# The last pair of experts: transfers in halves, the last down product by output columns, and the final products divided between VectorE and ScalarE

## The edit

The down transfer of expert 30 and the gate transfer of expert 31 are requested in two halves, each with its own semaphore, and the products that use them wait for each half. The last down product runs by output columns: the host lays its weights out so that the first two pieces hold columns 0 to 511; the array's two column halves take alternate blocks of the contraction, and the scatter adds them up in one full-height product for each bank. The first columns' result is copied and scattered during the second columns' product. The squares run after the second columns' copy, first columns first. VectorE multiplies the first columns by g_final before the inverse root is known; ScalarE multiplies them by the root, VectorE finishes the second columns. At the start, the second gate half of expert 2 is requested when the first gate product has ended, ahead of its biases, and the first expert's biases for gate and up are added together.

```diff
         w_down = [slot(4, 4, 4 * D), slot(5, 4, 4 * D)]
+        w_down_cols = [slot(4, DC, DC * 512), slot(5, DC, DC * 512)]
...
+        gained_y = v3(slots, TT, D, D)
...
-            refill(gate_full, 1, load_gate, 1, 0, 2)
+            refill(first_used, 2, load_gate, 1, 0, 2)
...
-            next_down(2 * more_pairs, E - 2)
-            next_gate(2 * one_less + 1, 1, E - 1)
+            for k, used, arrived in ((0, down_used, late_down), (1, down_full, down_loaded[1])):
+                refill(used, 2 * more_pairs, load_part, w_down[k], w_dn[E - 2, :, 4 * k * D:4 * (k + 1) * D], arrived)
+            for k, used, arrived in ((0, gate_used, late_gate), (1, gate_full, gate_loaded[1][1])):
+                refill(used, 2 * one_less + 2, load_part, w_gate[1][k], w_gu[E - 1, 0, :, 4 * k * D:4 * (k + 1) * D], arrived)
...
-                                 w_dn[E - 1, :, (4 * k + 2 * i) * D:(4 * k + 2 * i + 2) * D]).then_inc(last_down[k][i], 16)
+                                 A["w_down_last"][k, :, 2 * i * D:(2 * i + 2) * D]).then_inc(last_down[k][i], 16)
             load("g_final", gfin, A["g_final"].partition_broadcast(P))
-            for i in range(4):
-                t, at = i // 2, slice(i % 2 * 512, i % 2 * 512 + 512)
-                sp.wait_ge(out_ready, i + 1)
+            for t, n in ((0, 1), (0, 0), (1, 1), (1, 0)):
+                at = slice(n * 512, n * 512 + 512)
+                sp.wait_ge((first_out, out_ready)[n], t + 1)
                 sp.dma_start(out.rearrange("b (t p) d -> p (b t) d", p=P)[:, t, at], xn_v[:, t, at]).then_inc(stored, 16)
             sp.wait_ge(stored, 16 * 4)
...
+                mm.then_inc(first_used, 1)
                 pe.wait_ge(loaded["b_gu"], 16)
                 pe.wait_ge(first_chosen, 1)
-                bias(0, 0, bank_a, start=False).then_inc(gate_full, 1)
+                for n in range(2):
+                    for u, b in enumerate((bank_a, bank_b)):
+                        r = slice(32 * (2 * u + n), 32 * (2 * u + n) + 32)
+                        mm = nc.tensor.matmul(b[64 * n:64 * n + 64, :], chosen[r, 0, :], bgu[r, :],
+                                              start=(u == 1), stop=False, skip_group_check=True)
+                        if n == 1 and u == 0:
+                            mm.then_inc(gate_full, 1)
...
+            def last_scatter(n, t):
+
+                pe.wait_ge(last_res, n + 1)
+                nc.tensor.matmul(bank[Y_BANK[2 * t + n]][:, :], back[:, 1, t * P:(t + 1) * P], res[:, n, :],
+                                 start=False, stop=False, skip_group_check=True).then_inc(y_done, 1)
+
+            def last_rows(g):
+
+                for n, b in enumerate((bank_d, bank_a)):
+                    for i in range(DC):
+                        k, h, j = i // 4, i // 2 % 2, 2 * (i // 4) + i % 2
+                        if i % 4 == 0:
+                            if n == 0:
+                                pe.wait_ge(actT_ready, 2 * g + 1 + k)
+                            elif k == 1:
+                                last_scatter(0, 0)
+                            pe.wait_ge(last_down[n][k], 16)
+                        mm = nc.tensor.matmul(b[64 * (i % 2):64 * (i % 2) + 64, :], actT[:, j, h, :], w_down_cols[n][:, i, :],
+                                              start=(i < 2), stop=(i >= DC - 2), skip_group_check=True)
+                    mm.then_inc(last_full, 1)
+                last_scatter(0, 1)
+                for t in range(TT):
+                    last_scatter(1, t)
...
+                if late:
+                    loaded_by[2] = [late_down, down_loaded[1]]
+                if last:
+                    loaded_by[0] = [late_gate, gate_loaded[1][1]]
                 if first:
                     first_gate()
                     gate_rows()
                 else:
-                    projection(p, bank_a, w_gate[p], loaded_by[0], (by_pair, by_pair), gate_used, gate_full)
+                    projection(p, bank_a, w_gate[p], loaded_by[0], (16 if last else by_pair, by_pair), gate_used, gate_full)
...
-                if first:
-                    bias(1, p, bank_b)
...
-                arrived, counts = (last_down[0] + last_down[1], (16,) * 4) if last else ((turn_down, down_loaded[1]) if turn else loaded_by[2], (16 * (2 - p) if turn else by_expert, by_expert))
+                if last:
+                    last_rows(g)
+                    return
+                arrived, counts = ((turn_down, down_loaded[1]) if turn else loaded_by[2], (16 * (2 - p) if turn else 16 if late else by_expert, by_expert))
...
-            pe.wait_ge(res_ready, 2 * more_pairs + 2)
-            for t in range(TT):
-                scatter(1, t).then_inc(y_done, 1)
...
-                one_t = slice(t, t + 1)
-                dve.wait_ge(sumsq["h3"], 2 * t + 1)
-                link(V.tensor_scalar(h3_part[:, one_t], h3_ssq[:, 2 * t:2 * t + 1], 1.0 / D, EPS, ALU.mult, ALU.add))
-                dve.wait_ge(sumsq["h3"], 2 * t + 2)
-                V.scalar_tensor_tensor(out=rms[:, one_t], in0=h3_ssq[:, 2 * t + 1:2 * t + 2], scalar=1.0 / D,
-                                       in1=h3_part[:, one_t], op0=ALU.mult, op1=ALU.add).then_inc(meansq["h3"], 1)
+                dve.wait_ge(sumsq["h3"], t + 1)
+                V.tensor_tensor(gained_y[:, t, :], bank[Y_BANK[2 * t]][:, :], gfin[:, 0:512], ALU.mult).then_inc(y_gained, 1)
+                link(V.tensor_scalar(h3_part[:, t:t + 1], h3_ssq[:, 2 * t:2 * t + 1], 1.0 / D, EPS, ALU.mult, ALU.add))
+
+            def mean_of(t):
+
+                dve.wait_ge(sumsq["h3"], TT + t + 1)
+                V.scalar_tensor_tensor(out=rms[:, t:t + 1], in0=h3_ssq[:, 2 * t + 1:2 * t + 2], scalar=1.0 / D,
+                                       in1=h3_part[:, t:t + 1], op0=ALU.mult, op1=ALU.add).then_inc(meansq["h3"], 1)
+
+            def inverse_of(t):
+
                 dve.wait_ge(rooted["h3"], t + 1)
-                link(V.reciprocal(rstd[:, one_t], rms[:, one_t]))
-                for n in range(2):
-                    at = slice(n * 512, n * 512 + 512)
-                    V.scalar_tensor_tensor(out=xn_v[:, t, at], in0=bank[Y_BANK[2 * t + n]][:, :], scalar=rstd[:, one_t],
-                                           in1=gfin[:, at], op0=ALU.mult, op1=ALU.mult).then_inc(out_ready, 1)
+                link(V.reciprocal(rstd[:, t:t + 1], rms[:, t:t + 1]))
+                dve.sem_inc(inv_root["h3"], 1)
+
+            def second_columns(t):
+
+                V.scalar_tensor_tensor(out=xn_v[:, t, 512:1024], in0=bank[Y_BANK[2 * t + 1]][:, :], scalar=rstd[:, t:t + 1],
+                                       in1=gfin[:, 512:1024], op0=ALU.mult, op1=ALU.mult).then_inc(out_ready, 1)
+
+            mean_of(0)
+            inverse_of(0)
+            mean_of(1)
+            second_columns(0)
+            inverse_of(1)
+            second_columns(1)
...
                 if last:
-                    A_(warm, warm, ACT.Sqrt)
+                    return
...
-            for t in range(TT):
-                act.wait_ge(y_done, t + 1)
-                for n in range(2):
-                    i = 2 * t + n
-                    A_(junk3[:, i, :], bank[Y_BANK[i]][:, :], ACT.Square, accum_out=h3_ssq[:, i:i + 1]).then_inc(sumsq["h3"], 1)
+            A_(warm, warm, ACT.Sqrt)
+            act.wait_ge(last_full, 1)
+            A_(res[:, 0, :], bank[D_BANK][:, :], ACT.Copy).then_inc(last_res, 1)
+
+            def square_of(n, t):
+
+                act.wait_ge(y_done, 2 * n + t + 1)
+                i = 2 * t + n
+                A_(junk3[:, i, :], bank[Y_BANK[i]][:, :], ACT.Square, accum_out=h3_ssq[:, i:i + 1]).then_inc(sumsq["h3"], 1)
+
+            act.wait_ge(last_full, 2)
+            A_(res[:, 1, :], bank[A_BANK][:, :], ACT.Copy).then_inc(last_res, 1)
+            for n in range(2):
+                for t in range(TT):
+                    square_of(n, t)
+            for t in range(TT):
                 act.wait_ge(meansq["h3"], t + 1)
                 A_(rms[:, t:t + 1], rms[:, t:t + 1], ACT.Sqrt).then_inc(rooted["h3"], 1)
+            for t in range(TT):
+                act.wait_ge(y_gained, t + 1)
+                act.wait_ge(inv_root["h3"], t + 1)
+                A_(xn_v[:, t, 0:512], gained_y[:, t, :], ACT.Copy, scale=rstd[:, t:t + 1]).then_inc(first_out, 1)
...
+    a["w_down_last"] = np.asarray(given["w_down"]).reshape(E, 2, 2, 2, P, 2, 512)[E - 1].transpose(4, 3, 1, 0, 2, 5).reshape(2, P, 4 * D)
```

More of the change, by code:

```diff
@@ L311, in layer_kernel @@
         rooted = {n: sem("rooted_" + n) for n in "x mem lat o h1 h2 h3".split()}
-        inv_root = {n: sem("inv_root_" + n) for n in "x mem h1 h2".split()}
+        inv_root = {n: sem("inv_root_" + n) for n in "x mem h1 h2 h3".split()}
         normed = {n: sem("normed_" + n) for n in "lat h2".split()}
@@ L332, in layer_kernel @@
         first_used, first_back = sem("first_used"), sem("first_back")
-        turn_down, late_up = sem("turn_down"), sem("late_up")
```

(6 more changed lines are left out.)

## The program it belongs to

```python
def moe_ffn(a, w_router, b_router, w_gate_up, b_gate_up, w_down, b_down):
    ...
    y = jnp.zeros_like(t)
    for e in range(N_EXPERTS):
        gu = t @ w_gate_up[e] + b_gate_up[e]
        gate = jnp.minimum(gu[:, :D_EXPERT], SWIGLU_LIMIT)
        up = jnp.clip(gu[:, D_EXPERT:], -SWIGLU_LIMIT, SWIGLU_LIMIT)
        act = gate * jax.nn.sigmoid(SWIGLU_ALPHA * gate) * (up + 1.0)
        y = y + gates[:, e:e + 1] * (act @ w_down[e] + b_down[e])
    return y.reshape(b, s_len, d)
...
        h = h + moe_ffn(rmsnorm(h, g_ffn[l]), w_router[l], b_router[l], w_gate_up[l],
                        b_gate_up[l], w_down[l], b_down[l])
    return rmsnorm(h, g_final)
```

## Baseline

| what | before |
|---|---|
| median of 3 runs | 1131.26 us (1129.92 to 1131.43) |
| profiled execution, its own time | 1134.27 us |
| span of its profile | 1132.4 us |
| PE busy | 1088.3 us, 96% of the span |
| DVE, ACT busy | 248.5 us, 170.9 us |
| DMA, mean over the span | 384 GB/s |
| DMA, 1090 to 1095 us | 429 GB/s |
| DMA, 1120 to 1125 us | 0 GB/s |

### One profiled run, no edit

The page is one execution under the profiler, slowest core; times in us unless marked ns, Lnnn a source line. Parts: engine busy times, 40 slices in busy tenths (PEclk is TensorE's granted clock), DMA queues, the critical chain, the costliest instruction groups (busy, mean ns, idle before and its releaser), DMA issues.

```text
span 1132.4 us, 13295 instructions
## 1 busy us (share of the span) xinstructions
PE 1088.3 (96%) x5272; PEld 473.5 (42%) x5272; DVE 248.5 (22%) x710; ACT 170.9 (15%) x381; POOL 4.1 (0%) x11
## 2 busy tenths in 40 slices
PE   9999999999999999999999999999999999999987
PEld 5878747524343434343324243434343333333322
DVE  1336623411212112121212121211121211111112
ACT  1315514211111101010101010101010101010002
POOL 0000100000000000000000000000000000000000
PEclk9999999999999999999999999999999999999999
DMA  9456148599999999999999999999999999999994
GB/s 368 180 227 255 55 179 361 210 397 428 427 428 430 427 429 429 431 435 431 428 435 433 428 431 433 427 427 432 432 429 432 435 429 429 436 429 428 434 421 203
DMA packets 24495, 434.31 MB, mean 384 GB/s; under 512 B 2960, under 2 KB 3344, under 8 KB 6032
## 3 DMA queue, kind: packets, MB, share of 16 engines
q1 hardware_dynamic: 23888, 431.77, 89.7%
q10 hardware_dynamic: 576, 2.10, 0.5%
HBM read 432.81 MB, written 1.05 MB: 383 GB/s over the span
## 4 chain that ended last, share of the span: by engine, by line
PE 67%; DMA 29%; DVE 1%; issue 1%; SPq 1%; ACT 1%; DVEq 0%
PE bank L962 22%; PE bank L1091 17%; DMA gains_late<-in_w_gate_up 13%; DMA slots<-in_w_down 13%; PE bank L588 7%; PE bank L934 5%; DMA mid<-in_w_gate_up 3%; PE bank L735 2%; PE bank L975 2%; PE bank L622 2%; PE bank L577 1%; PE bank L952 1%; PE bank L833 1%; PE bank L811 1%; PE bank L611 1%
## 5 line engine op out<-in xcount | busy, mean ns | idle before, releaser
L1091 PE MATMUL bank<-slots,work 128*64 128x512 f32 x1024 | 233.6, 604 | 16.0 <-DMA slots<-in_w_down 11.1
L962 PE MATMUL bank<-slots,work 128*64 128x512 f32 x992 | 217.3, 594 | 6.0 <-DMA slots<-in_w_gate_up 6.0
L1091 PEld LDWEIGHTS bank<-slots,work 128*64 128x64 f32 x1024 | 71.6, 138 | 154.6 <-issue 135.1
L962 PEld LDWEIGHTS bank<-slots,work 128*64 128x64 f32 x992 | 71.2, 137 | 150.9 <-issue 150.9
L1520 DVE TENSOR_SCALAR work<-bank 128x512 f32<-128x512 f32 x32 | 22.1, 692 | 453.9 <-PE bank L962 450.2
L962 PE MATMUL bank<-mid,work 128*64 128x512 f32 x512 | 113.4, 595 | 5.0 <-DMA mid<-in_w_gate_up 5.0
L962 PE MATMUL bank<-gains_late,work 128*64 128x512 f32 x512 | 113.3, 595 | 2.8 <-DMA gains_late<-in_w_gate_up 2.8
L962 PEld LDWEIGHTS bank<-mid,work 128*64 128x64 f32 x512 | 35.3, 137 | 82.3 <-issue 72.9
L975 PE MATMUL bank<-work 64*128 64x512 f32 x256 | 67.9, 628 | 0.7 <-ACT work L1778 0.7
L962 PEld LDWEIGHTS bank<-gains_late,work 128*64 128x64 f32 x512 | 35.4, 137 | 79.0 <-issue 72.9
L1533 DVE TENSOR_SCALAR work<-bank 128x256 f32<-128x256 f32 x64 | 27.0, 421 | 180.4 <-PE bank L962 180.4
(11 more groups left out here) (215 smaller groups left out, 698.9 us busy)
## 6 DMA issues: line engine op xcount, KB each, us to landing
slots<-in_w_gate_up SPq DMA_DIRECT2D x21, 4096.0 KB, 30.0
slots<-in_w_down SPq DMA_DIRECT2D x19, 4096.0 KB, 19.6
slots<-in_w_down SPq DMA_DIRECT2D x24, 2048.0 KB, 14.5
mid<-in_w_gate_up SPq DMA_DIRECT2D x11, 4096.0 KB, 28.3
slots<-in_w_gate_up SPq DMA_DIRECT2D x21, 2048.0 KB, 14.7
gains_late<-in_w_gate_up SPq DMA_DIRECT2D x10, 4096.0 KB, 31.5
gains_late<-in_w_gate_up SPq DMA_DIRECT2D x11, 2048.0 KB, 17.5
mid<-in_w_gate_up SPq DMA_DIRECT2D x10, 2048.0 KB, 15.4
```

The costliest lines, as they stand in the source:

```text
L962: mm = nc.tensor.matmul(b[64 * n:64 * n + 64, :], lhsT(c), w[c // 4][:, c % 4, n * 512:(n + 1) * 512], start=(first and c == 0), stop=(c = ...
L1091: mm = nc.tensor.matmul(bank_d[64 * n:64 * n + 64, :], actT[:, j, h, :], w_down[k][:, i % 4, n * 512:(n + 1) * 512], start=(i == 0), stop= ...
```

## Measured

New time over old: 0.9985, so close to no change.

| | before | changed |
|---|---|---|
| median of 20 runs | 1131.51 us (1129.92 to 1133.26) | 1129.80 us (1128.61 to 1131.39) |
| ratio to before | | 0.9985, 95% interval 0.9979 to 0.9991 |
| profiled execution, its own time | 1134.27 us | 1129.25 us |
| span of its profile | 1132.4 us | 1127.5 us |

The change makes the kernel faster by 1.7 us; the interval of the ratio stands for 1.0 to 2.4 us. The forecast was 1126.9 us, 4.4 us faster, and its range ended at 1129.2 us.

The account below looks back on a forecast made before the run. The prediction took the weight stream to set the pace in the last experts and a serial tail the end. Gains of 2.95, 0.9 and 0.6 us were summed to 4.4 us: 1126.9 us, range 1125.0 to 1129.2.

Parts of the forecast that it names:

- The halves: Before expert 30's down and expert 31's gate product: releasing each at its first 2 MB removes both idle stretches, 2.95 us.
- the stream stays ahead of the later products: Products after the two halved ones: weights arrive in time, since the gate can't start earlier than down and biases allow.
- The tail: Last copy to last VectorE product: 7.36 us becomes 6.5 with the inserted scatter, 0.9 us gained.
- The estimate from the last copy to the last product: End of the kernel: 5.6 us without the inserted scatter, where before took 7.36 us.
- The scatter put into the down product: Last down product: one scatter inserted there costs about 0.9 us, raising the 5.6 us estimate to 6.5.
- The start: First expert: expert 2's second gate half is requested before the biases of 1.07 us; 0.6 us gained.
- The strongest way to a slower kernel: Last experts: halves land nearly together and late, idle doubles (2.95 us more), tail gain is eaten; about 1134.2 us; slower 0.03.

## Review

### Why the prediction was wrong

It forecast faster, and the kernel is faster, but by 1.7 us instead of 4.4. Three terms made up the sum. The first was too large by 1.2 us, the second had the wrong sign, and the third named the wrong part of the change. The main cause of what was gained is that two products start on the first half of their weights, 1.73 us; what is missing went into a wait for the last up weights, 1.13 us, and into a tail that gained nothing.

**The halves: 2.95 us forecast, 1.73 us measured.** The mechanism held: TensorE no longer idles 1.32 and 1.63 us for the last byte of 4 MB. With whole transfers put back alone, idle stretches of 1.33 and 1.61 us returned, the last down product started 1.73 us later, counted from the end of expert 29's down product, and the kernel took 1130.94 us, the time of before within its uncertainty. This is the main cause of the gain. The step that failed is "the stream stays ahead of the later products". It was argued from TensorE's side alone, and the rows it named held no landing time of the last up weights. Counted from the end of expert 29's down product, their first half landed after 34.1 us with whole transfers and 34.3 us with halves; the gate product ended earlier, so TensorE waited 1.13 us there. With 1 MB left out of the transfers ahead of them, they landed 2.5 us sooner, the wait was gone and the kernel took 1128.19 us. The Trainium skill, "DMA: Bandwidth & Descriptors", section on queues, rings and completion order, says that each DMA engine takes up a ring's descriptors in order; the traces agree, in that cutting the earlier transfers in two left this landing where it was (34.1 and 34.3 us).

**The tail: 0.9 us forecast as a gain, 0.72 us measured as a loss.** From the last down product's start to the end, before took 16.98 us and the changed kernel 17.70. The estimate from the last copy to the last product was 5.6 us and came out at 5.68 (7.36 before): 1.68 us gained, as forecast. The scatter put into the down product costs 1.2 us and not 0.9: from the product's start to the last copy it is 8.34 us, and was 7.14. What the sum left out is the end behind the last product. It was 2.48 us and is 3.68 us, because all four stores are now requested within 1.4 us: the last one is requested 0.41 us behind the last product instead of 0.03, and lands after 2.8 us instead of 2.0. With two of the stores left out it was 2.5 us again. Before, two of the stores had been under way while VectorE still worked on the second tile. So 1.20 us lost by the scatter and 1.20 us by the stores stand against 1.68 us. With the old tail put back under the halves the kernel took 1128.96 us, 0.84 us less than with the new one; there the old down product, starting earlier, waits 0.35 us for its last piece, and its tail takes 17.55 us. So with the halves the new tail costs 0.15 us more than the old one; with whole transfers it costs 0.58 us (17.56 against 16.98). Of the 0.72 us, 0.57 (17.55 against 16.98) is thus what the earlier start costs even the old tail. The 0.84 us aren't seen in the tail of that trace: it was 0.86 us ahead before the two kernels differ. The size of the loss in the time is open between these; a gain of 0.9 us is excluded.

**The start: 0.6 us forecast, 1.1 us gained on TensorE for another reason, and not shown to reach the end in full.** The earlier request was held to bring the gain. With the request alone put back behind the biases, TensorE ran no later: it came to a wait for down weights, 240 us into the experts, 236.96 us after its first gate product, and 236.94 us with the early request. That kernel took 1128.81 us, 1.0 us less than the changed one, which its trace doesn't account for. What gains is that gate and up biases are added together: eight instructions in 1.09 us, where four took 1.07 us twice. With them apart again, the first up product started 2.38 us after the first bias instead of 1.28 us, and TensorE came to that wait after 238.10 us. From there on the landing of weights counts too: the wait was 0.16 to 1.89 us, and 550 us later kernels that were alike so far lay up to 1.84 us apart. With the biases apart the kernel took 1130.47 us, 0.67 us more than the changed one, and the intervals of the two ratios overlap (0.9981 to 0.9999, 0.9979 to 0.9991). The Trainium skill, "TensorEngine Tiling (Array Packing)", section on tiling modes, states that different tiles of the array can load weights and multiply in parallel; these products use 32 rows each, and the trace agrees: twice the instructions took 1.09 us in place of 1.07.

The terms as the traces have them are 1.7 + 1.1 - 0.7 = 2.1 us, inside the measured 1.0 to 2.4 us; since the 1.1 us isn't followed to the end, this agreement is no proof of the sum. The strongest way to a slower kernel, halves that land nearly together and double the idle time, did not occur: neither of the two products waits for its weights any more.

### What to carry to other kernels

When a transfer is cut so that work can begin earlier, look up when the next transfers land before you count the whole idle time as gained: the work moves up only to the next landing. When outputs are finished faster, count the stores as well: here four bunched ones ended the span 1.2 us later behind the last product. And align two traces at a common event behind the noise before you read a difference of a few microseconds from their spans; even then, kernels alike up to there lay up to 1.84 us apart some 790 us after their common start.

### What was not expected of the hardware

The full-height scatter costs TensorE twice the time: four products over all 128 rows took 1.12 + 2.84 = 3.96 us, where before four products over 64 rows each, two at a time, took 1.99 us for the same four banks. Adding two partial sums in the scatter gave up the two row groups' running side by side.

The granted clock fell to 0.50 (1.2 GHz) from 217 to 220 us in the profiled execution of before, after TensorE had been busy for 0.35 us of the microsecond from 216 to 217; in the changed kernel's it stayed at 1.00 although it had been busy for only 0.36 us from 215 to 216. In the six traces of the experiments the clock stayed at 1.00 from 214 to 219 us and the same gather took 2.05 us, as in the changed kernel. With a single trace of before it stays open whether the drop differs from execution to execution or hangs on that kernel.
